# Encoder block on eight cores: full-column value products, pool stores from ScalarE, and a reordered start and seam

## The diff under test

In the value products of a 64-token unit the probabilities are used with all 128 columns, of which 64 are not read later; the buffers PT and PM are cleared once for that. The stores of u go to ScalarE's queue right behind the copy, with three buffers in place of two. The eight transposing loads of the first output chunk (`p3_at(0)`) stand behind the last attention stores on SyncE. In the start, scaling of the second chunk and the casts of Wk stand further ahead in their lists, and matmuls whose result nobody reads (`p1_warm`) are put in. Copies of the short chunk are split between VectorE and ScalarE, units of the second head group take their last block first, and both meta products of the next tile come with a tile's last block.

```diff
@@ -240,7 +240,7 @@
         second += [('QT%d' % i, [128, KC, 4, 128], BF16) for i in range(2)] + [('KR1', [128, KC, 8, 64], BF16)]
         second += [('QT2', [128, KC, 4, 128], BF16)] + [('ATT%d' % i, [128, D], BF16) for i in range(2)]
         second += [('Us%d' % i, [128, D], BF16) for i in range(2)] + [('PT%d' % i, [128, 4, 8, 128], BF16) for i in range(2)]
-        second += [('KR2', [128, KC, 8, 64], BF16)] + [('VP1_%d' % q, [128, VW], BF16) for q in range(3)]
+        second += [('KR2', [128, KC, 8, 64], BF16)] + [('VP1_%d' % q, [128, VW], BF16) for q in range(3)] + [('Us2', [128, D], BF16)]
         esz = {BF16: 2, F32: 4}
         nbytes = lambda shape, ty: int(np.prod(shape[1:])) * esz[ty]
         T = {}
@@ -340,6 +340,12 @@
                             out=UW[cs][k][0:avail, :], in_=u_d[r0:r0 + avail, :]),
                              reads=[('u_d', tt) for tt in range(r0 // 128, (r0 + avail - 1) // 128 + 1)],
                              writes=[('UW', cs, k), ('UW', cs, k, 'a')], dma=('UW', cs, k))
+                if q == 'sync':
+                    p3_at(ci)
+
+            def p3_at(ci):
+                s0, sn, t0, nt = p3chunks[ci]
+                cs = ci % 2
                 for fc in range(KC):
                     S.op('sync', lambda e, fc=fc: e.dma_start(
                         out=AB[cs][:, fc, :], in_=at_d[t0 * 128:t0 * 128 + 512, fc * 128:fc * 128 + 128], transpose=True),
@@ -451,6 +457,8 @@
             if True:
                 ctmp = T['ctmp']
                 S.op('scalar', lambda e: e.dma_start(out=ctmp[:], in_=ident_d), writes=['ctmp'], dma='c0')
+                Vs = several('Vs', 4)
+                S.op('vector', lambda e: e.memset(Vs[3][:], 2.0), writes=[('Vs', 3)])
                 S.op('vector', lambda e: e.tensor_copy(ident[:], ctmp[:]), reads=['ctmp'], writes=['ident'])
                 S.op('scalar', lambda e: e.dma_start(out=gT[:], in_=gT_d), writes=['gT'], dma='c1')
                 S.op('vector', lambda e: e.memset(epsb[:], EPS), writes=['epsb'])
@@ -497,7 +505,7 @@
                 NX = 4
                 X, XN, HT, KTs, Vs, VH = (several(n, k) for n, k in (('X', 4), ('XN', 2), ('HT', 2), ('KTs', 2), ('Vs', 4), ('VH', 2)))
                 junk, KMs, STG = T['junk'], T['KMs'], several('STG', 2)
-                for i in range(4):
+                for i in range(3):
                     S.op('vector', lambda e, i=i: e.memset(Vs[i][:, :, 64:65], 2.0), writes=[('Vs', i)])
 
                 chunks = [(4 * c, 4) for c in range(NCH)] + [(NMAIN, 3)]
@@ -578,9 +586,9 @@
                         if ci < NCH:
                             evac(ev1(), lambda kdst=kdst: kdst(0, 8), lambda ksrc=ksrc: ksrc(8), [PS(pb)], [('KTs', hs)])
                         else:
-                            evac('scalar', lambda kdst=kdst: kdst(0, 4), lambda ksrc=ksrc: ksrc(4), [PS(pb)], [('KTs', hs)])
-                            evac('scalar', lambda kdst=kdst: kdst(4, 4), lambda ksrc=ksrc: ksrc(4), [PS(pb)], [('KTs', hs)])
-                            evac('scalar', lambda fc=fc: KMs[:, fc, :], lambda pb=pb: banks[pb][:, 256:384], [PS(pb)], ['KMs'])
+                            evac('scalar' if fc % 2 else 'vector', lambda kdst=kdst: kdst(0, 4), lambda ksrc=ksrc: ksrc(4), [PS(pb)], [('KTs', hs)])
+                            evac('scalar' if fc % 2 else 'vector', lambda kdst=kdst: kdst(4, 4), lambda ksrc=ksrc: ksrc(4), [PS(pb)], [('KTs', hs)])
+                            evac('scalar' if fc % 2 else 'vector', lambda fc=fc: KMs[:, fc, :], lambda pb=pb: banks[pb][:, 256:384], [PS(pb)], ['KMs'])
                     if fcs[-1] < KC - 1:
                         return
                     S.op('gpsimd', lambda e, hs=hs, ci=ci: e.dma_start(out=kT_d[ci], in_=KTs[hs][:]),
@@ -657,22 +665,41 @@
                     p1_load(0, j)
                 for i in range(4):
                     p1_weight(i)
+                def p1_warm(n):
+
+                    for _ in range(n):
+                        S.op('tensor', lambda e: e.matmul(banks[7][:, 0:512], Vs[3][:].rearrange('p a b -> p (a b)')[:, 0:128],
+                                                                   Vs[3][:].rearrange('p a b -> p (a b)')[:, 0:512], start=True, stop=True),
+                             reads=[('Vs', 3)], writes=[PS(7)])
+
+                p1_warm(34)
+                p1_front(0, 0)
                 for j in range(4):
-                    p1_front(0, j)
                     p1_T(0, j)
+                    p1_warm(6)
+                    if j < 3:
+                        p1_front(0, j + 1)
                     p1_HTevac(0, j)
+                p1_warm(6)
                 for j in range(4):
                     p1_load(1, j)
                 for i in range(4, 8):
                     p1_weight(i)
                 p1_consts()
                 p1_keep(0)
+                p1_wcast(0)
                 for j in range(4):
-                    p1_wcast(j)
+                    if j < 3:
+                        p1_wcast(j + 1)
+                    else:
+                        p1_front(1, 0)
+                        p1_front(1, 1)
                     p1_K(0, [2 * j, 2 * j + 1])
                 for j in range(4):
-                    p1_front(1, j)
                     p1_T(1, j)
+                    if j < 2:
+                        p1_front(1, j + 2)
+                        p1_warm(5)
                     p1_HTevac(1, j)
                     p1_wcast(4 + j)
                 p1_keep(1)
@@ -722,7 +749,7 @@
 
             if True:
                 HT2 = [T['HT2_%d' % i] for i in range(2)]
-                QT, KR, VC, PT, PM, ATT, Us = (several(n, k) for n, k in (('QT', 3), ('KR', 3), ('VC', 2), ('PT', 2), ('PM', 2), ('ATT', 2), ('Us', 2)))
+                QT, KR, VC, PT, PM, ATT, Us = (several(n, k) for n, k in (('QT', 3), ('KR', 3), ('VC', 2), ('PT', 2), ('PM', 2), ('ATT', 2), ('Us', 3)))
                 VP = [[T['VP%d_%d' % (i, q)] for q in range(3)] for i in range(2)]
                 HTm, KM, VMb = T['HTm'], T['KM'], T['VMb']
                 KMR = [('KM', i) for i in range(2)]
@@ -815,6 +842,9 @@
 
                 p2_load(0)
                 S.op('vector', lambda e: e.memset(KM[:], 0.0), writes=KMR)
+                for i in range(2):
+                    S.op('vector', lambda e, i=i: e.memset(PM[i][:], 0.0), writes=[('PM', i, g) for g in range(2)])
+                    S.op('gpsimd', lambda e, i=i: e.memset(PT[i][:], 0.0), writes=[('PT', i, b) for b in range(4)])
                 S.op('vector', lambda e: e.memset(VMb[:], 0.0), writes=VMR)
                 k_need(0)
                 for par in range(2):
@@ -883,10 +913,10 @@
                         us = st2['us']
                         evac('scalar', lambda: Us[us][:, cg * 512:(cg + 1) * 512], lambda: banks[pb][:, :], [PS(pb)], [('Us', us)])
                         if cg == 1:
-                            st2['us'] = 1 - us
+                            st2['us'] = (us + 1) % 3
                             r = (c * 4 + j) * 128
-                            late.append(lambda: S.op('sync', lambda e: e.dma_start(out=u_d[r:r + 128, :], in_=Us[us][:]),
-                                                     reads=[('Us', us)], writes=[('u_d', c * 4 + j)], dma=('sU', us)))
+                            S.op('scalar', lambda e: e.dma_start(out=u_d[r:r + 128, :], in_=Us[us][:]),
+                                 reads=[('Us', us)], writes=[('u_d', c * 4 + j)], dma=('sU', us))
                         if g == 7 and c < NCH:
                             p2_load(c + 2)
 
@@ -937,6 +967,8 @@
                             xi = 3 + 2 * w
                             b['E'] = (lambda hs: XT[0:nk, xi, hs, :]); b['eres'] = ('XT', xi)
                         out.append(b)
+                        if G == 1 and two:
+                            out = out[-1:] + out[:-1]
                     return out
 
                 def p2_qk(ui, bi):
@@ -970,7 +1002,7 @@
                     t, s, G = units[ui]
                     n = TILES[t]['nq'] * 16
                     S.op('tensor', lambda e: e.matmul(
-                        banks[4 + par][0:n, 0:260], PM[t % 2][:, G, s, 0:n], VMb[:, G, par, :, :].rearrange('p a b -> p (a b)'),
+                        banks[4 + par][:, 0:260], PM[t % 2][:, G, s, :], VMb[:, G, par, :, :].rearrange('p a b -> p (a b)'),
                         start=True, stop=False), reads=[('PM', t % 2, G)] + VMR, writes=[PS(4 + par)])
 
                 def p2_pv(ui, par, bi, last):
@@ -982,7 +1014,7 @@
                     for jj in range(4):
                         h = 2 * (4 * G + jj) + par
                         S.op('tensor', lambda e, jj=jj, h=h: e.matmul(
-                            banks[4 + par][0:n, jj * 65:(jj + 1) * 65], PT[ps][0:nk, bi, par * 4 + jj, 0:n],
+                            banks[4 + par][:, jj * 65:(jj + 1) * 65], PT[ps][0:nk, bi, par * 4 + jj, :],
```

(6 more changed lines are left out.)

## The program it belongs to

```python
h = rms_norm(concat([meta_tokens, x]), norm_g)        # D = 1024
u, g_pool, q, k, v, g_na = split(h @ w_in, 6 x 1024)
pooled = centred_mean(u, windows 2/4/8/16) - u         # 4 channel groups
pool_out = (pooled @ w_pool per group) * pool_scale * silu(g_pool)
# 16 heads of 64; 8x16 neighbourhood on a grid 64 wide, plus 16 meta keys
p = softmax([q.k_meta/8 + meta_bias, q.k_grid/8 + rpb])
na_out = (p_meta @ v_meta + p_grid @ v_grid) * silu(g_na)
y = rms_norm(x + concat([pool_out, na_out]) @ w_out, final_g)
```

## The kernel as it stood

| what | before |
|---|---|
| time, median of 3 runs | 1791.51 us (1787.72 to 1793.96) |
| the profiled execution: its time, its span | 1791.31 us, 1789.8 us (slowest core; others from 1775.8) |
| TensorE busy / ScalarE / VectorE / GpSimd | 94% / 46% / 56% / 6% |
| TensorE busy in 0 to 30, 30 to 60, 60 to 90 us | 8.62, 14.48, 24.67 us |
| granted clock in these three stretches | 1.00, 0.83, 0.83 |
| DMA share in these three stretches | 0.97, 0.96, 0.43 |
| TensorE busy, clock in 520 to 600 us (attention) | 74.40 of 80 us, 0.96 |
| TensorE busy, clock in 1080 to 1100 us (the seam) | 14.27 of 20 us, 0.57 |
| a store of u, issue on SyncE's queue, median | 372 ns |

### Its profile

One profiled execution on the slowest core, in us unless ns is written; L12 is line 12 of the kernel. 1 busy time (PEld: TensorE's weight loads), 2 busy tenths in 40 slices (PEclk: granted clock), 3 DMA queues, 4 the chain that ended last, 5 costly groups with the idle time before them and its releaser, 6 DMA issues.

```text
span 1789.8 us, 39151 instructions; the slowest of 8 cores (1775.8 to 1789.8 us)
## 1 busy us (share of the span) xinstructions
PE 1690.7 (94%) x13832; PEld 872.0 (49%) x13832; DVE 998.9 (56%) x1893; ACT 824.1 (46%) x1231; POOL 107.1 (6%) x184
## 2 busy tenths in 40 slices
PE   4699999999998999998999997999999999999998
PEld 1344554444455554554555554444444444444443
DVE  2344444443465674665777774556655665556654
ACT  2356676331366764666766672323323233323332
POOL 1011021111000000000000010000000000000000
PEclk9799999999999999999999998999999999999999
DMA  9679778664645575565543458843566336653421
GB/s 256 209 212 268 255 239 243 201 165 146 167 128 149 146 186 157 149 175 147 143 125 120 141 142 236 228 88 115 140 171 155 92 96 171 171 103 126 113 95 59
DMA packets 157445, 287.61 MB, mean 161 GB/s; under 512 B 63235, under 2 KB 85251, under 8 KB 148679
## 3 DMA queue, kind: packets, MB, share of 16 engines
q1 hardware_dynamic: 113159, 170.51, 33.3%
q0 software_dynamic: 34880, 91.46, 18.8%
q10 hardware_dynamic: 9216, 23.14, 4.7%
HBM read 193.33 MB, written 100.90 MB: 164 GB/s over the span
## 4 chain that ended last, share of the span: by engine, by line
PE 83%; DMA 6%; ACT 3%; issue 3%; SPq 2%; DVE 2%; ACTq 0%; DVEq 0%; POOL 0%; POOLq 0%
PE bankpair L421 19%; PE bankpair L859 9%; PE bankpair L370 9%; PE bankpair L397 9%; PE bankpair L604 9%; PE bankpair L572 9%; PE bankpair L878 7%; PE bankpair L984 4%; PE bankpair L953 4%; DMA u_s<-sb_Us 2%; DMA sb_WS<-w_in 2%; ACT sb_PT L959 2%; PE bankpair L972 1%; PE bankpair L358 1%; PE bankpair L551 1%
## 5 line engine op out<-in xcount | busy, mean ns | idle before, releaser
L959 ACT ACTIVATE sb_PT<-bankpair 128x1024 bf16<-128x1024 f32 (+1 forms) x368 | 318.9, 922 | 182.1 <-PE bankpair L953 97.6
L421 PE MATMUL bankpair<-sb_Wo,sb_MIX 128*128 128x512 bf16 x1536 | 333.6, 379 | 0.0
L965 DVE TENSOR_TENSOR sb_PT<-sb_PT,sb_FT 128x1024 bf16<-128x1024 bf16 (+1 forms) x264 | 175.3, 667 | 121.6 <-ACT sb_PT L959 120.0
L421 PEld LDWEIGHTS bankpair<-sb_Wo,sb_MIX 128*128 128x128 bf16 x1536 | 150.2, 98 | 181.4 <-issue 0.7
L878 PE MATMUL bankpair<-sb_Wz,sb_HT 128*128 128x512 bf16 x768 | 203.6, 389 | 15.1 <-ACT sb_Us L215 13.0
L572 PE MATMUL bankpair<-sb_HT,sb_Wk 128*128 128x512 bf16 (+1 forms) x832 | 188.9, 382 | 11.0 <-ACT sb_Wk L215 5.2
L859 PE MATMUL bankpair<-sb_HT,sb_Wq 128*128 128x512 bf16 x768 | 191.6, 380 | 0.1
L604 PE MATMUL bankpair<-sb_Wv,sb_HT 128*128 128x512 bf16 x816 | 183.9, 379 | 0.0
L370 PE MATMUL bankpair<-sb_HT,sb_Wg 128*128 128x512 bf16 x768 | 182.5, 381 | 0.0
L427 ACT ACTIVATE sb_junk<-sb_Y 128x1024 bf16<-128x1024 f32 x48 | 50.7, 1057 | 262.9 <-DVE sb_Y L424 262.9
L397 PE MATMUL bankpair<-sb_HT,sb_Wg 128*128 128x512 bf16 x768 | 167.7, 379 | 0.0
(11 more groups left out here) (97 smaller groups left out, 1702.7 us busy)
## 6 DMA issues: line engine op xcount, KB each, us to landing
sb_X<-xall SPq DMA_DIRECT2D x51, 512.0 KB, 6.3
sb_XR<-xall SPq DMA_DIRECT2D x48, 512.0 KB, 5.0
y<-sb_O POOLq DMA_DIRECT2D x48, 512.0 KB, 5.4
sb_HT<-hT_s SPq DMA_DIRECT2D x23, 1024.0 KB, 6.0
sb_KR<-kT_s SPq DMA_DIRECT2D x14, 1024.0 KB, 8.7
sb_UW<-u_s SPq DMA_DIRECT2D x54, 256.0 KB, 7.3
kT_s<-sb_KTs POOLq DMA_DIRECT2D x13, 1024.0 KB, 8.4
v_s<-sb_Vs POOLq DMA_DIRECT2D x49, 260.0 KB, 3.8
```

The lines of the kernel that those rows point to most:

```text
L421: S.op('tensor', lambda e, po=po, kc=kc, cg=cg, j=j: e.matmul(banks[po][:, :], MIX[:, kc, j * 128:(j + 1) * 128], Wo[kc // 4][:, kc % 4, c ...
L959: S.op('scalar', lambda e: e.activation(out=PT[ps][0:nk, bi, :, 0:n].rearrange('p (a b) q -> p a b q', a=2), in_=bank2[sp][0:nk, :].rearra ...
L965: S.op('vector', lambda e: e.tensor_tensor(out=PT[ps][0:nk, bi, :, 0:n], in0=PT[ps][0:nk, bi, :, 0:n], in1=bl['E'](hs), op=ALU.mult), read ...
```

## Measured

New time over old: 0.9864, so faster.

The changed kernel takes 1764.72 us (median of 4 runs, 1762.72 to 1772.99) against 1790.67 us for the kernel before: a ratio of 0.9864, 95% interval 0.9834 to 0.9895. That is 26 us less; 37 were forecast. The profiled execution is the longest of the four, 1772.99 us with a span of 1771.5 us (before: 1791.31 and 1789.8), so the traces can account for a little less than the medians show: on the mean of the eight cores it lasted 1762.5 us, where the average over this kernel's executions is 1758.5.

A forecast was written before the change was run, and what follows sets the result against it. TensorE, busy 94% of the span, was taken to set the time nearly everywhere, with the start bounded by weight loads. Terms: 10 + 16 - 4 + 12 - 2 + 5 = 37 us, so 1755 us, range 1738 to 1776.

The forecast's parts named there:

- The pool stores: Attention: third buffer and stores off SyncE's queue remove TensorE's buffer waits, 16 us, less 4 us for ScalarE's issues.
- 16 us for the removed waits: Attention: nearly all of TensorE's 13.0 us waiting for pool values' buffers goes, with some low clock after each wait.
- 4 for ScalarE's issues: Attention: ScalarE issues about 50 stores at 0.37 us, 18 us in all, of which 4 us reach TensorE.
- The full columns: Value products of 64-token units: some 700 weight loads take 98 ns instead of 117, partly hidden; 5 us gained.
- The start: Before attention: second chunk's K products begin 8 us earlier and warming matmuls give 2 us; 10 us gained.
- 8 us, from squaring the last X tile sooner: Start: scaling placed ahead of two weight casts lets the second chunk's K products begin 8 us earlier.
- 2 us, from a raised clock: Start: warming matmuls bring the second chunk's 64 K products from 15.76 back to 13.81 us.
- The seam: Between attention and output stage: an 8.4 us normalisation wait goes, with most low clock behind it; 12 us gained.
- the 2 us for late transposes: Output stage: transposing loads now run there, mostly covered by about 16 us of gate products; 2 us lost.
- the 12 us of the seam: Attention's end: attention stores no longer held behind eight transposing loads, removing an 8.4 us wait and most low clock.
- The strongest way to the other side: Attention and first output chunk: ScalarE's issues, clearings delay exponentials, late transposes stall; near 1800 us; slower had chance 0.04.

## Afterwards

### Why the prediction was right in direction, and 11 us too far

**The main cause of the gain is attention, through two parts that were put back one at a time.** Both were put back in a kernel with plain loads in the output stage and compared with that kernel unchanged. With the stores of u back on SyncE and two buffers, attention and seam took 11.2 us more on the mean core, and TensorE's waits for the pool buffers came back with 11.8 us; the time was lost in the third, the sixth and the ninth attention tile, the same three in which the kernel before lost it. With the value products of 64-token units back at 64 columns the two stretches took 9.0 us more, of which 6.8 lie in the four tiles that have such products, and the rest is within what traces of the same code differ by. Together that is 18 us. The two stretches shrank by 23.8 us (649.4 to 625.5, rounded apart), and by 26.9 to the mean of five traces with the changed attention (622.5). So 6 to 9 us are left, which roughly fit the move of the first chunk's attention loads out of the last tile: that tile took 37.1 us before and takes 26.4 to 28.2 in the traces with the changed attention. The order of the blocks and the pairing of the meta products were not undone by any run, and what they give or cost stays open: TensorE's waits for VectorE's normalisation rose from 3.4 to 8.9 us on the mean core, and were still 7.8 and 7.9 with either part put back.

**The pool stores: right.** I counted 16 us for the removed waits and 4 for ScalarE's issues, 12 net; 11.2 were measured. The price was as foreseen: an issue takes 0.33 us on ScalarE, and the waits for the exponentials are 4.0 us shorter on the mean core when the stores go back to SyncE. Before that price the gain is 15 for the 16, with some luck: the 13.0 us from which I worked were the longest of the eight cores (7.8 to 13.0, mean 9.9), and the slower work between the waits gave back 5 us where I had added 3.

**The full columns: right, at most a little undersized.** I took some 700 loads of 64 columns (704 it is), 19 ns dearer than those of 128, and held a part of them hidden: 5 us. 6.8 were measured in the tiles that have them, 5.0 to 7.7 by which trace of the same code one compares with: 7 to 11 ns for each. The Trainium skill (TensorE: Matmul & The Clock Gate, Weight-path perf modes) says that fast weight load is on "when the number of weights is 128" and the type isn't float32; the trace agrees in kind, 98 ns for 128 columns against 110 to 117 for half as many. The twofold that the page gives is for the same load with and without it, which no run here compares.

**The start: the step that failed is how far the first K products of the second chunk move, and what warming gives them.** I counted 8 us, from squaring the last X tile sooner, and 2 us, from a raised clock. The squares did come 9.9 us earlier (51.20 us for 61.06), but then another chain set the time: three copies by VectorE, with transposes on TensorE between them, took 9.2 us from the squares to the K products, where 5.3 us had passed before. So the products began 5.9 us earlier (60.44 against 66.35 us) and took no less (16.74 against 15.76 us for 64): in the 16 us ahead of them TensorE had idled 3.67, 2.23, 1.55 and 1.66 us between short groups. The warming matmuls at the very start had lost their effect on most cores before the first real products: on the slowest core they ended at 22.0 us, the products began at 25.40, and 16 of them took 5.14 us against 5.38 without warming. Where the clock was still up (16 of 64 cores in eight traces), the first V product came only 0.7 us sooner than elsewhere. In all it came 4.7 us earlier on the mean core, and 1.9 of them were lost where the short chunk's copies were shared with VectorE: they stand ahead of the copy that TensorE's transposes wait for, 2.53 us in place of 0.97. That last loss is read from the traces and was not isolated by a run.

**The seam and the output stage: the step that failed is the 2 us for late transposes, and the 12 us of the seam were too many.** For the transposes I looked at the attention values alone, and they came in time. What came late was behind them in the same list: the x tiles to which the first output products are added. In the changed kernel they are issued at 1110.6 us, behind two batches of eight transposing loads of 11.4 and 12.5 us; VectorE waited 16.9 us for the first one on that core, the eight accumulation banks filled up, TensorE stood for 4.5 us and then ran eight products in 3.57 us in place of 1.89. The second chunk's gates took 35.4 us on the mean core against 29.4, and the stage lost 6.0 us there and nowhere else. With plain loads in place of the transposing ones and the x tiles issued first, these gates were back at 29.4 us on nearly every core. The 12 us of the seam came from a wait of 8.4 us on the slowest core; on the other seven the same wait was 1.9 to 4.3 us, and the seam shrank by 7.6 us on the mean core. With the attention loads put back into the last tile the seam took 12.4 us more and the output stage lost nothing, which shows that the move acts there; but these were plain loads by rows, which held TensorE for 12 to 14 us on every core.

**Sum.** By parts on the mean core: start 2.8 where 10 were counted (4.7 less 1.9), pool stores 11 for 12, full columns 7 for 5, the seam 6 to 9 for 12, the output stage minus 6 for minus 2. That is 21 to 24 for 37; the mean core of the profiled executions shows 20, and the medians of the slowest core 26. The forecast of 1755 us missed the median by 10, and the largest part of that, 7 us, is the start. It ended inside the range although the start, the seam and the output stage each gave less than I had counted; the full columns made up for 2 us of that.

The strongest way to the other side, that ScalarE's issues and the clearings would delay the exponentials, did act with 4 us on the mean core by the run that put the stores back (in all, the waits for the exponentials rose from 7.7 to 14.6 us), far from enough. The clearing itself, two memsets of 3.5 us on GpSimd from 441.2 us, ended at 448.2, before the first scores at 456.3.

### What to carry to other kernels

When a blocking batch is moved down an in-order list, ask of everything that stands behind its new place when it is needed; the loads that nobody spoke of (here the x tiles) are the ones that become late. A store that frees a buffer did well right behind the copy that fills it, with a third buffer, though the engine that copies is 65% busy: 49 issues of 0.33 us cost 4 us of waits and saved 12. Before moving one instruction ahead, follow the chain behind it: here the squares came 9.9 us sooner and the products that need them 5.9. Before warming TensorE, ask whether the first real products are what the next stage waits for: here the next stage came only 0.7 us sooner even where the clock was still up. And before a difference of a few us between two traces is explained, see how far two traces of the same code differ: here up to 7.6 us in 622.

### What the runs showed of the hardware that was not expected

In one kernel, 32 plain loads kept SyncE 16 us in the first two output chunks, where they could go at once, and 58 to 64 us from the third on, where SyncE waited within the batch for loads just issued (45.1 us in 24 waits); 32 others, by whole rows and with no such wait, took 14.9 to 17.0 us in each of five chunks. The Trainium skill (DMA: Bandwidth & Descriptors, Issuing engines are not separate DMA queues) holds that issuing from several engines saves only the time on the sequencer, "usually small relative to the DMA itself". One transposing load agrees with that here, 1.4 us of issue against a median of 6.1 us from issue to landing. But eight in a row hold SyncE's list for 11.4 to 12.5 us, and what stands behind them is issued that much later: the x tiles, for which VectorE then waited 16.9 us. Taking the stores of u off that list, with a third buffer, was worth 11 us to the mean core.

The wait of TensorE of 4.5 us at the second chunk's gates was followed by products at half rate (3.57 us for 1.89), so on that core the 4.5 us, with the 1.2 us behind it, came to 10.1 us (39.5 us for this chunk's gates against 29.4).
